# First norm's token factors moved behind the products, x and weights loaded in turn, w_in with tokens stationary

## What was changed

- x is no longer loaded whole ahead of the weights: each quarter comes in front of a pair of weight chunks.
- h is x times the gain alone. ScalarE writes its high part and VectorE its low part straight from the turned x in PSUM. The token factors (rx; its second pair of columns is half of the first) are applied by ScalarE and VectorE as they take each accumulator of w_in and w_gate, and for alow by a spread copy.
- val, gate, qk and gr are formed tokens by features like the others; the gated value, qk and gr are then turned by eight transposes each and copied.
- The squares of x, the mean, its rsqrt and the spread come later. GLU moves from chunk 20 to 19, the first tap from 21 to 22, CONV_LN from 56 to 57.
- The first pair of w_up is written apart from the loop; the spread of the second norm's factors stands behind its seventh chunk, and VectorE's copy of them at UP1 + 10 for UP1 + 3.

```diff
-GLU = 20
+GLU = 19
 DECAY = 28
 SILU_R = LAST["gr", 0] + 5
-CONV_LN = 56
+CONV_LN = 57
...
-        for q in range(4):
-            sp.dma_start(xtok[:, :, q * W:(q + 1) * W],
-                         x[0, :, q * W:(q + 1) * W].rearrange("(t p) n -> p t n", p=P)).then_inc(x_landed[q], 16)
...
+                if c < START and c % 2 == 0:
+                    q = c // 2
+                    sp.dma_start(xtok[:, :, q * W:(q + 1) * W],
+                                 x[0, :, q * W:(q + 1) * W].rearrange("(t p) n -> p t n", p=P)).then_inc(x_landed[q], 16)
...
+        def turn_tokens(dst, src, at=0):
+
+            for j in range(QD):
+                for t in range(TT):
+                    mm = nc.tensor.transpose(dst[:, j, t * P:(t + 1) * P], src[:, t, at + j * P:at + (j + 1) * P], ident[:])
+            return mm
+
+        def turn_input(q):
+
             pe.wait_ge(x_landed[q], 16)
             if q >= 2:
-                pe.wait_ge(xq_taken, q - 1)
-            for j in range(QD):
-                for t in range(TT):
-                    k = 4 * q + j
-                    mm = nc.tensor.transpose(dst[:, j, t * P:(t + 1) * P], xtok[:, t, k * P:(k + 1) * P], ident[:])
-            mm.then_inc(xq_turned, 1)
-        spread(1, flat(acc[1]), 1)
+                pe.wait_ge(unit_split, U_H + 2 * (q - 2) + 2)
+            turn_tokens(turned(q), xtok, q * W).then_inc(xq_turned, 1)
+
+        turn_input(0)
...
-            if name in ("val", "gate", "qk", "gr"):
+            if name in ("val", "gate", "qk", "gv", "gr", "mq", "mk", "mq2", "mk2", "mv", "gA", "gB", "gC"):
                 if c < START:
                     pe.wait_ge(unit_split, U_H + c + 1)
-                feature_chunk(c, s, h_hi, h_lo, 2 * j, first, last)
-            elif name in ("gv", "mq", "mk", "mq2", "mk2", "mv", "gA", "gB", "gC"):
                 token_chunk(c, s, h_hi, h_lo, 2 * j, first, last)
...
+            if c in (0, 2, 4):
+                turn_input(c // 2 + 1)
+            if c == GLU - 2:
+                pe.wait_ge(glu_ready, 1)
+                turn_tokens(turned(0), tokens(val)).then_inc(glu_turned, 1)
+            if c == GLU + 1:
+                pe.wait_ge(par_ready, 1)
+                spread(1, fb[:, 1, :], 1)
+            if c == LAST["qk", 0] + 3:
+                wait_taken(pe, NUMBER["qk", 0])
+                pe.wait_ge(glu_taken, 1)
+                turn_tokens(turned(0), gqk[:].rearrange("p (t n) -> p t n", t=TT)).then_inc(gqk_turned, 1)
+            if c == LAST["gr", 0] + 5:
+                pe.wait_ge(gr_ready, 1)
+                pe.wait_ge(gqk_ready, 1)
+                turn_tokens(turned(0), tokens(gr)).then_inc(gr_turned, 1)
...
-        pe.wait_ge(unit_split, U_X1 + 3)
-        spread(8, fb_flat, 1)
-
-        def up(c0, pairs, group0, u_first):
-            with pe.Fori(0, pairs) as i:
-                for part in range(2):
-
-                    pe.wait_ge(taken[part], i + group0 // 2)
-                    if part == 1 and u_first:
-                        pe.wait_ge(rB_taken, 1)
-                    for j in range(8):
-                        if part == 0 and u_first and j % 2 == 0:
-                            pe.wait_ge(unit_split, U_X1 + j // 2 + 1)
-                        wide_chunk(c0 + 8 * part + j, part, 2 * j, j == 0, j == 7, i, 16)
+        def pair(c0, group0, i, opening):
+
+            for part in range(2):
+                if opening and part == 1:
+                    pe.wait_ge(rB_taken, 1)
+                pe.wait_ge(taken[part], i + group0 // 2)
+                for j in range(8):
+                    if opening and part == 0 and j % 2 == 0:
+                        pe.wait_ge(unit_split, U_X1 + j // 2 + 1)
+                    wide_chunk(c0 + 8 * part + j, part, 2 * j, j == 0, j == 7, i, 16)
+                    if opening and part == 0 and j == 6:
+                        spread(8, fb_flat, 1)
+
+        def up(c0, pairs, group0, opening):
+
+            if opening:
+                pair(c0, group0, 0, True)
+            with pe.Fori(1 if opening else 0, pairs) as i:
+                pair(c0, group0, i, False)
...
+        act.wait_ge(gain_ready, 1)
+        for c in range(START):
+            high(c)
+            q = c // 2
+            act.wait_ge(xq_turned, q + 1)
+            for k in (2 * c, 2 * c + 1):
+                last = A.mul(h_hi[:, k, :], turned(q)[:, k % QD, :], par[:, R_MIX + k:R_MIX + k + 1])
+            last.then_inc(unit_high, 1)
+            if c % 2:
+                act.wait_ge(x_landed[q], 16)
+                for t in range(TT):
+                    last = A.activation(junk[:, 2 * q + t, :], xtok[:, t, q * W:(q + 1) * W], ACT.Square,
+                                        accum_out=small[:, 4 * t + q:4 * t + q + 1])
         last.then_inc(ssq_ready, 1)
...
+        def take_scaled(number, dst, col):
+
+            src = tokens(acc[number % 2])
+            for t in range(TT):
+                last = A.mul(dst[:, t, :], src[:, t, :], rx[:, col + t:col + t + 1])
+            return last
...
+            if c == GLU + 2:
+                earlier()
+                act.wait_ge(glu_turned, 1)
+                A.copy(apad[:, :, TAPS - 1:], turned(0)).then_inc(glu_taken, 1)
+            if c == LAST["qk", 0] + 7:
+                earlier()
+                act.wait_ge(gqk_turned, 1)
+                A.mul(gqk[:, 0:2 * S], fa[:, 0, :], GLA_DK ** -0.5)
+                A.copy(gqk[:, 2 * S:4 * S], fa[:, 1, :]).then_inc(gqk_ready, 1)
+            if c == LAST["gr", 0] + 9:
+                earlier()
+                act.wait_ge(gr_turned, 1)
+                A.copy(gr[:], turned(0)).then_inc(gr_taken, 1)
...
-        dve.wait_ge(ssq_ready, 1)
-        step(V.tensor_reduce(ms[:, 0:TT], small[:, 0:4 * TT].rearrange("p (t q) -> p t q", t=TT), AX_X, ALU.add))
-        sync()
-        V.tensor_scalar(ms[:, 0:TT], ms[:, 0:TT], 1.0 / D, EPS, ALU.mult, ALU.add).then_inc(ms_ready, 1)
-        split(0)
-        dve.wait_ge(rs_spread, 1)
-        V.tensor_copy(rB[:], acc[1][:, 0, :]).then_inc(rb_ready, 1)
-        dve.wait_ge(rb_ready, 1)
-
-        dve.wait_ge(gain_ready, 1)
-        dve.wait_ge(xq_taken, 2)
         for c in range(START):
-            if c >= 4:
-                dve.wait_ge(xq_taken_act, c // 2 - 1)
-            if c >= 2:
-                dve.wait_ge(unit_split, c - 1)
-            for j in range(2):
-                k = 2 * c + j
-                last = V.scalar_tensor_tensor(full[:, c % 2, j, :], xT[:, k, :], par[:, R_MIX + k:R_MIX + k + 1],
-                                              rB[:], ALU.mult, ALU.mult)
-            last.then_inc(unit_full, 1)
-            if c:
-                split(c)
-            unit(U_H + c)
+            split(c)
+            dve.wait_ge(unit_high, U_H + c + 1)
+            for k in (2 * c, 2 * c + 1):
+                last = V.scalar_tensor_tensor(h_lo[:, k, :], turned(c // 2)[:, k % QD, :], par[:, R_MIX + k:R_MIX + k + 1],
+                                              h_hi[:, k, :].bitcast(F32), ALU.mult, ALU.subtract)
+            last.then_inc(unit_split, 1)
...
-            V.tensor_tensor(gt[:], tokens(acc[number % 2]), bias[:, k % 2, :].unsqueeze(1).broadcast_to([P, TT, W]),
-                            ALU.add).then_inc(taken[number % 2], 1)
+            for t in range(TT):
+                last = V.scalar_tensor_tensor(gt[:, t, :], tokens(acc[number % 2])[:, t, :], rx[:, t:t + 1], bias[:, k % 2, :],
+                                              ALU.mult, ALU.add)
+            last.then_inc(taken[number % 2], 1)
...
+            V.scalar_tensor_tensor(val[:], tanhg[:], 1.0, val[:], ALU.add, ALU.mult).then_inc(glu_ready, 1)
...
+            if c == START:
+                earlier()
+                x_mean(1)
+            if c == START + 1:
+                earlier()
+                dve.wait_ge(rs_ready, 1)
+                V.tensor_copy(rx[:, 0:TT], ms[:, 0:TT])
+                V.tensor_scalar(rx[:, TT:2 * TT], ms[:, 0:TT], 0.5, None, ALU.mult).then_inc(rx_ready, 1)
...
+            if c == GLU + 5:
+                earlier()
+                dve.wait_ge(rs_spread, 1)
+                V.tensor_copy(rB[:], fb[:, 1, 0:S]).then_inc(rb_ready, 1)
+            if c == LAST["alow", 0] + RING:
+                earlier()
+                dve.wait_ge(rb_ready, 1)
+                dve.wait_ge(chunk_used, LAST["alow", 0] + 1)
+                V.tensor_tensor(alow[:], acc[NUMBER["alow", 0] % 2][0:GLA_RANK, 0, :], rB[0:GLA_RANK, :],
+                                ALU.mult).then_inc(taken[NUMBER["alow", 0] % 2], 1)
+            if c == GLU + 3:
+                dve.wait_ge(glu_taken, 1)
...
-            if c == UP1 + 3:
+            if c == UP1 + 10:
```

More of the change, by code:

```diff
@@ L163, in trunk @@
     small = new("small", [P, 16])
+    rx = new("rx", [P, 4])
     bias = new("bias", [P, 2, W])
@@ L249, in trunk @@
     xq_turned = sem("xq_turned")
-    xq_taken, xq_taken_act = sem("xq_taken"), sem("xq_taken_act")
+    rx_ready = sem("rx_ready")
```

(83 more changed lines are left out.)

11 lines of the change are left out of this document (1 added, 10 removed).

## The program it belongs to

```python
h = rms_norm(x, norm_mix_g[i])               # x * rsqrt(mean(x*x) + EPS) * g, one factor per token
z = h @ w_in[i]
z_glu, gq, gk, gv, gr, ga, mq, mk, mv = jnp.split(z, offsets, axis=-1)
y_a = conformer_conv_branch(z_glu, ...)      # val * sigmoid(gate), causal convolution of 31 taps, layer norm, silu, product
y_b = gla_branch(gq, gk, gv, gr, ga, ...)    # gated linear attention, times silu(gr)
y_c = moba_branch(mq, mk, mv, ...)           # q and k normed per head, softmax attention
gates = jax.nn.sigmoid(h @ w_gate[i] + b_gate[i]).reshape(b_sz, s, N_BRANCH, d)
merged = gates[:, :, 0] * y_a + gates[:, :, 1] * y_b + gates[:, :, 2] * y_c
x = x + merged @ w_out[i]
h = rms_norm(x, norm_ffn_g[i])
u = causal_dwconv(h @ w_up[i], ffn_conv_w[i])
```

## The kernel as it stood

| | before |
|---|---|
| median of 3 runs | 1601.5 us (1599.9 to 1601.93) |
| profiled execution | 1599.58 us, span 1597.5 us |
| mean granted TensorE clock | 0.998 |
| PE (TensorE) busy | 1580.4 us, 99% |
| DVE (VectorE) busy | 1049.3 us, 66% |
| ACT (ScalarE) busy | 777.8 us, 49% |
| moved over the span | 297.16 MB, mean 186 GB/s |
| high part of one chunk, L833 | 1050 ns |
| low part of one chunk, L1121 | 1223 ns |
| first transpose of x on TensorE | at 5.15 us |
| scaling of h for one chunk, L1162 | 0.88 us |

### One profiled run, no edit

How to read it: one execution, slowest core, us unless ns; L and a number is a source line. 1 busy time by engine, 2 the same in 40 slices (tenths; PEclk the granted TensorE clock), 3 DMA queues, 4 the chain that set the end, 5 groups by cost and what they waited for, 6 DMA issues and landing times.

```text
span 1597.5 us, 22228 instructions
## 1 busy us (share of the span) xinstructions
PE 1580.4 (99%) x8194; PEld 1352.0 (85%) x8194; DVE 1049.3 (66%) x1219; ACT 777.8 (49%) x903; POOL 34.3 (2%) x52
## 2 busy tenths in 40 slices
PE   7999999999999999999999999999999999999998
PEld 7989888888888888888888888888888888888887
DVE  6598766665567546655577777764457777765554
ACT  6444554444555444454555455543345555554543
POOL 5000000000000000000000000000000000000000
PEclk9999999999999999999999999999999999999999
DMA  7666665555655666666555666565665666655564
GB/s 239 178 182 173 183 177 166 183 180 170 200 176 177 188 202 194 186 192 184 173 174 182 197 194 188 189 192 194 193 190 179 179 197 195 190 191 186 175 204 147
DMA packets 155955, 297.16 MB, mean 186 GB/s; under 512 B 9559, under 2 KB 11955, under 8 KB 155888
## 3 DMA queue, kind: packets, MB, share of 16 engines
q1 hardware_dynamic: 155376, 296.00, 60.8%
q0 software_dynamic: 480, 0.25, 0.1%
q10 hardware_dynamic: 32, 0.01, 0.0%
HBM read 294.12 MB, written 2.10 MB: 185 GB/s over the span
## 4 chain that ended last, share of the span: by engine, by line
PE 97%; DVE 1%; ACT 1%; DMA 0%; issue 0%; POOL 0%; SPq 0%; ACTq 0%; DVEq 0%
PE psum L483 20%; PE psum L499 19%; PE psum L500 19%; PE psum L501 19%; PE psum L486 11%; PE psum L462 2%; PE psum L463 2%; PE psum L464 2%; PE psum L594 1%; PE psum L639 0%; DMA xtok<-in_x 0%; DVE w_lo L1121 0%; PE psum L650 0%; PE psum L524 0%; PE psum L627 0%
## 5 line engine op out<-in xcount | busy, mean ns | idle before, releaser
L1121 DVE TENSOR_TENSOR w_lo<-raw,w_hi 128x1024 fp32r<-128x1024 f32 x550 | 670.1, 1223 | 466.0 <-ACT w_hi L833 465.2
L833 ACT CAST w_hi<-raw 128x1024 fp32r<-128x1024 f32 x550 | 575.6, 1050 | 645.9 <-PE psum L501 448.0
L483 PE MATMUL psum<-h_both,w_hi 128*128 128x512 f32 x1408 | 352.6, 392 | 0.0
L483 PEld LDWEIGHTS psum<-h_both,w_hi 128*128 128x128 f32 x1408 | 253.3, 189 | 45.3
L499 PE MATMUL psum<-w_hi,h_both 128*128 128x512 f32 x736 | 291.0, 395 | 0.0
L501 PE MATMUL psum<-w_hi,h_both 128*128 128x512 f32 x736 | 286.7, 390 | 0.0
L500 PE MATMUL psum<-w_lo,h_both 128*128 128x512 f32 x736 | 286.6, 389 | 0.0
L486 PEld LDWEIGHTS psum<-h_both,w_lo 128*128 128x128 f32 x1408 | 192.1, 190 | 13.7
L486 PE MATMUL psum<-h_both,w_lo 128*128 128x256 f32 x1408 | 196.3, 282 | 0.0
L501 PEld LDWEIGHTS psum<-w_hi,h_both 128*128 128x128 f32 x736 | 138.2, 188 | 29.4
L499 PEld LDWEIGHTS psum<-w_hi,h_both 128*128 128x128 f32 x736 | 138.2, 188 | 28.4 <-issue 0.3
(11 more groups left out here) (255 smaller groups left out, 1365.8 us busy)
## 6 DMA issues: line engine op xcount, KB each, us to landing
raw<-in_w_up SPq DMA_DIRECT2D x176, 512.0 KB, 3.7
raw<-in_w_gate SPq DMA_DIRECT2D x96, 512.0 KB, 3.7
raw<-in_w_in SPq DMA_DIRECT2D x90, 512.0 KB, 3.6
raw<-in_w_down SPq DMA_DIRECT2D x88, 512.0 KB, 4.5
raw<-in_w_out SPq DMA_DIRECT2D x32, 512.0 KB, 4.1
raw<-in_w_ple_gate SPq DMA_DIRECT2D x32, 512.0 KB, 4.1
raw<-in_w_moba_out SPq DMA_DIRECT2D x16, 512.0 KB, 3.9
raw<-in_w_conv_out SPq DMA_DIRECT2D x8, 512.0 KB, 3.9
```

The costliest lines, as they stand in the source:

```text
L483: nc.tensor.matmul(wide[part][:, j, :], w_hi[:, c % RING, w], h_both[:, kt + k, :, :].rearrange("p h s -> p (h s)"), start=first and k == ...
L833: A.copy(w_hi[:, c % RING, :], raw[:, c % RING, :]).then_inc(chunk_high, 1)
L1121: V.tensor_tensor(w_lo[:, c % RING, :], raw[:, c % RING, :], w_hi[:, c % RING, :].bitcast(F32), ALU.subtract).then_inc(chunk_split, 1)
```

## Expected

The prediction took TensorE, busy for 99% of the span, to bound the kernel. Its terms, 3.5 + 0.4 + 2.2 = 6.1 us off 1601.5, gave 1595.4 us, range 1591 to 1600.

## Measured

Change in run time: -0.48%.

The changed kernel took 1593.19 us (median of 5, 1592.96 to 1594.53) beside 1601.44 us (median of 5) for the kernel before: a ratio of 0.9952, 95% interval 0.9937 to 0.9966, that is 5.4 to 10.1 us less. The two profiled executions differ by 6.7 us, 1597.5 to 1590.8 us of span.

The account below looks back on a forecast made before the run.

Parts of the forecast that it names:

- the three places: Where the forecast saw time to gain on TensorE: the kernel's start, the products of w_in, the entry to w_up.
- the three terms: Forecast gains: 3.5 us at the start, 0.4 in the products of w_in, 2.2 at the entry to w_up.
- the start: Kernel's opening: first product near 10 us instead of 15.6, with 3 to 4 of the 5.6 us kept.
- the entry to w_up: Ahead of w_up: TensorE's 2.26 us idle for the factors goes once the spread moves behind the seventh chunk, about 2.2 us.
- the products of w_in: Gate, qk and gr: 24 token chunks save 3.6 us, three new turns give back 3.2; net nearly nothing.
- The way to the other side: VectorE at the taps and x loads starving the opening: gaps of some 5 and 6 us, ending at 1606; slower 0.04.

## Review

### Why the prediction was right

The prediction said 1595.4 us with a range of 1591 to 1600; the median is 1593.19 us. The direction and the three places held. Each of the three terms came out larger than forecast by about 0.3 to 0.4 us in the pair of first profiles, and about 1.5 us of the difference of the medians lie outside that pair.

- **Main cause.** The change takes stops of TensorE away at two places, and TensorE is busy for 99% of the span. One is the start: with the quarters of x loaded in turn with the weights, and the token factors applied behind the products, the first product starts at 10.04 us for 15.61. With all of x loaded first again and all else as changed, it starts at 14.12 us and the kernel takes 1597.11 us, 3.9 more. The other is the entry to w_up: with the spread of the factors back in its old place alone, the idle 2.26 us return and the kernel takes 1595.91 us, 2.7 more. The two are 6.6 us of the 8.25 us by which the medians differ; the products of w_in add a net 0.7 us in the trace, and about 1 us is left that no single edit shows.
- **The start, forecast at 3 to 4 us.** By the first product of chunk 8 the changed kernel leads by 3.93 us. The forecast of the first product (near 10 us, from a weight chunk near 7, 1.05 for the high part, 1.22 for the split and 0.9 for the low part) met 10.04 from 6.84. The 1.6 us between 5.57 and 3.93 go to the three turns of x that now stand between products, at 0.79 us each and about 0.1 us in the products behind each, less the 1.1 us that chunks 1 to 7 save by their new form; chunk 0 takes 4.4 us in either kernel. Loads of x beside w starved nothing: TensorE has no gap behind its first product.
- **The products of w_in, forecast at nearly nothing.** With the four groups put back to features by tokens alone the kernel takes 1598.41 us, 5.2 more; so the new form is worth 5.2 us in 32 chunks, and 0.154 us a chunk in the trace. It comes from the count of products, as the columns of a chunk are the same in sum: one product of 512 columns costs 2.73/12 = 0.2275 us and one of 256 costs 0.12, which fits 0.42 ns a column and about 13 ns for each product, and a chunk has 12 for 24 of them. Each product comes with a weight load, and no run tells which of the two holds the 13 ns. In the slow opening the fixed part is not seen: there products of 256 columns start 0.213 us apart and those of 512 columns 0.427. The Trainium skill, page "TensorE: Matmul & The Clock Gate", section "Wait — 56ns, not 53.3ns?", has a fixed cost on each matmul, of about 2.5 ns, that shows only at the full clock; the kind agrees with these figures, the size does not, and the measured one decides here. The new turns give back less than was forecast, 0.79 us each from first transpose to next product and not 1.06, which was the drawn-out length of eight transposes and overlaps what follows. The net from chunk 8 on is 0.7 us for 0.4 forecast: 24 x 0.154 = 3.7, less three turns at about 0.9 with the slower first products behind them, 2.7, less the first norm's spread, which moved into this stretch, about 0.4.
- **The entry to w_up, forecast at 2.2 us.** In the pair of first profiles it is 2.5 us (a lead of 4.19 us ahead of it, 6.70 behind). The forecast took the 2.26 us of idle time of the profile's row, which counts from the end of the product before; from start to start it is 2.65 us (767.48 to 770.13) for a product's 0.23, which makes 2.42, and the spread itself costs 0.44 there and 0.36 where it now stands. But in a second profile of the kernel before, the same idle time of 2.26 us was followed by about 3 us at a granted clock of 0.50, which cost 1.47 us more, and that execution's 1601.63 us is near the kernel's median where the first profile's, at 1599.58, is its fast edge. The prediction took the idle time for the whole price of the stop, and a slow stretch behind it was no term of its sum. Whether the other executions of the kernel before have such a stretch is not shown: only two were profiled. Of 20 executions of it, the fastest two (1599.5 and 1599.6 us) have a mean granted clock of 0.998 and the nine slowest (from 1601.87 us) 0.996, which fits; but the mean is 0.998 in both profiles, with the slow stretch and without, so it does not decide. With the stop put back alone into the changed kernel, the one profile taken shows 1.00 behind it, and all six executions lie within 0.5 us of each other. So the stop does not always bring the slow stretch, and what else it takes is open.
- **The way to the other side did not come about.** It was that VectorE, slower under the taps than a token chunk (2.85 for 2.73 us), would use up its lead, and TensorE would stop at the taps and the turns. From 11 to 240 us no wait of TensorE is listed in the changed kernel's trace. VectorE's deficit of 0.12 us a chunk is made up in chunks without a tap, where it waits for ScalarE again. Cutting each new turn from eight transposes to two gained 0.65 us of TensorE's time a turn, 1.95 us for the three in the trace, and 1.1 us in the median: the turns cost their own length, and nothing waits on them.
- **Not forecast, and small.** Between 225 and 755 us the changed kernel loses 0.4 us again. VectorE now takes each gate's accumulator with two operations of 0.74 us for one of 1.22, and the wait of the first turn of the merged gates grew from 0.19 to 0.37 us. The lead is 4.45 us at that first turn and 4.18 behind the three that follow. That VectorE's two operations are the whole cause was not tested.
- **A difference between executions that belongs to no term.** Near the end, VectorE waits for a store of the output to land, and the low parts that TensorE needs wait behind it. TensorE's weight load waited there for 0 us in three of the eight profiles and for 0.2 to 0.8 us in the others, among them the second one of the kernel before (0.5 us).

### What to carry to other kernels

Where one engine is busy 99% of the span, count only its stops and its own instructions: here three loads that were not yet needed stood ahead of the first weight chunk, and moving it forward was worth 3.9 us, the largest part of the gain. The width of a product is worth reading from the pitch, since each one carries a fixed cost beside its columns (about 13 ns here); but where the narrow form spares a transpose, the two about cancel: from chunk 8 on the wide form won 3.7 us and its turns gave 2.7 back. And a stop of TensorE can have a second price, a lower clock behind it, 1.5 us in one of three profiles here; profile the kernel before twice, and compare its profiled time with the median, before taking an idle time for the price of a stop.

### What the runs showed of the hardware that was not expected

- The same idle time of 2.26 us was followed by a granted clock of 0.50 in one execution of the kernel before and of 1.00 in two (the kernel before, and the changed kernel with the spread put back). TensorE had been busy without a gap ahead of it in all three. The cost where it fell was 1.47 us.
- The products of the opening start at the slow pace for a time that differs between executions. In four profiles of kernels with the same code up to chunk 0 (the changed kernel twice, with the spread of the second norm's factors put back, with two transposes a turn), it took 4.44, 4.23, 4.32 and 5.26 us from the first product to the turn behind it, for 2.73 at the full rate; so profiles of like kernels differ by 1 us there, and their ends should be compared only with that taken out. The Trainium skill, page "TensorE: Matmul & The Clock Gate", section "What's actually happening", says of this slow start that it varies from run to run of one kernel; these traces agree.
- In the changed kernel the granted clock's row reads 1.00 while products of 512 columns start 0.42 us apart, nearly twice the 0.23 us of later ones. In the kernel before, the row of the opening does show it, 0.57 from 15 to 18 us. So in the opening go by the distance between starts, not by the row.
- At the slow pace of the opening, products of 512 columns start 0.427 us apart and those of 256 columns 0.213, exactly half. At the full rate it is 0.2275 and 0.12: the fixed part of about 13 ns a product is seen at the full rate alone.
